# Modulation weights ahead of the constants, biases and prompt rows in a two-layer flow step

## The diff under test

The two conditioning vectors get a semaphore of their own (`cond_in`). On the queue, four modulation units go ahead of the shape constants and the biases, and the other four ahead of the prompt's rows. TensorE no longer waits for the constants at its start; in block 0 of layer 0 it waits for them at the fifth slice, where it now adds the biases. `ident` of the transposes lies in `kc`, the shape constants.

```diff
+BIAS_STEP = 4
@@ sync
-            sp.dma_start(condraw[:, 0, :], c_ctx.rearrange("(p c) -> p c", p=P)).then_inc(const_in.sem, 16)
-            sp.dma_start(condraw[:, 1, :], c.rearrange("o (p c) -> p (o c)", p=P)).then_inc(const_in.sem, 16)
-            sp.dma_start(kc[:, :], shape_k).then_inc(const_in.sem, 16)
-            sp.dma_start(brow[:, :], b_mod.rearrange("l (r n) -> (l r) n", n=256)).then_inc(const_in.sem, 16)
-            sp.dma_start(x[:, 0, :], x_prompt.rearrange("o p d -> (o p) d")).then_inc(x_in[0].sem, 16)
+            sp.dma_start(condraw[:, 0, :], c_ctx.rearrange("(p c) -> p c", p=P)).then_inc(cond_in.sem, 16)
+            sp.dma_start(condraw[:, 1, :], c.rearrange("o (p c) -> p (o c)", p=P)).then_inc(cond_in.sem, 16)
...
-                    for unit in early_units(0):
+                    for unit in early_units(0)[:BIAS_STEP]:
                         load(0, unit)
+                    sp.dma_start(kc[:, :], shape_k).then_inc(const_in.sem, 16)
+                    sp.dma_start(brow[:, :], b_mod.rearrange("l (r n) -> (l r) n", n=256)).then_inc(const_in.sem, 16)
+                    for unit in early_units(0)[BIAS_STEP:]:
+                        load(0, unit)
+                    sp.dma_start(x[:, 0, :], x_prompt.rearrange("o p d -> (o p) d")).then_inc(x_in[0].sem, 16)
                     sp.dma_start(x[:, 1:3, :], x_sample.rearrange("o (t p) d -> p (o t) d", p=P)).then_inc(x_in[1].sem, 16)
@@ tensor
-            pe.wait_ge(const_in.sem, 64)
             pe.wait_ge(cond_zero.sem, 3)
             pe.wait_ge(cond_ready.sem, 1)
...
-                if ch == 0:
+                if ch == (BIAS_STEP if l == 0 and b == 0 else 0):
+                    if l == 0 and b == 0:
+                        pe.wait_ge(const_in.sem, 32)
@@ scalar
-            act.wait_ge(const_in.sem, 64)
+            act.wait_ge(cond_in.sem, 32)
             act.wait_ge(cond_zero.sem, 3)
             act.activation(cond[:, :, 0:2], condraw[:, :, :].rearrange("p k c -> p c k"), ACT.Silu)\
                 .then_inc(cond_ready.sem, 1)
+            act.wait_ge(const_in.sem, 32)
@@ vector
-            dve.wait_ge(const_in.sem, 64)
+            dve.wait_ge(const_in.sem, 32)
@@ gpsimd
-            pool.wait_ge(const_in.sem, 64)
+            pool.wait_ge(const_in.sem, 32)
```

More of the change, by code:

```diff
@@ L581, in build @@
         gathered = [signal(f"gathered{i}", 16) for i in range(TILES)]
-        cond_zero, cond_ready = signal("cond_zero"), signal("cond_ready")
+        cond_in, cond_zero, cond_ready = signal("cond_in"), signal("cond_zero"), signal("cond_ready")
         rows_folded = signal("rows_folded", 1)
```

## What the kernel has to compute

```python
def modulation(cond, w_mod, b_mod):                       # w_mod (2, 1024, 6144), b_mod (2, 6144)
    m = jax.nn.silu(cond) @ w_mod + b_mod
    return jnp.split(m[:, None, :], 6, axis=-1)

def context_layer(x, c_ctx, p, l):                        # latent_layer: the same with c, and caches
    shift1, scale1, gate1, shift2, scale2, gate2 = modulation(c_ctx[None, :], p['w_mod'], p['b_mod'])
    h = x * (1 + scale1) + shift1
    ... = project(h, p['w_in'])                           # one matmul, 1024 columns in
    ...                                                   # three kinds of attention, @ w_out
    x = post_norm_residual(x, y, gate1, p['ln1_w'], p['ln1_b'])
    return channel_sublayer(x, shift2, scale2, gate2, p)  # top-2 of 32 SwiGLU experts, LayerNorm
```

## The kernel as it stood

| | |
|---|---|
| time, median of 3 | 1208.18 us |
| profiled execution, its own time | 1204.98 us |
| span of the profile | 1203.1 us |
| TensorE matmul busy | 1047.1 us (87%) |
| chain that ended last | TensorE 69%, DMA 17% |
| modulation slices, line 922 | 360 matmuls, 49.1 us busy |
| DMA, mean over the span | 286 GB/s |

### One profiled run, no edit

The page is one execution under the profiler, slowest core; times in us unless marked ns, Lnnn a source line. Parts: engine busy times, 40 slices in busy tenths (PEclk is TensorE's granted clock), DMA queues, the critical chain, the costliest instruction groups (busy, mean ns, idle before and its releaser), DMA issues.

```text
span 1203.1 us, 16527 instructions
## 1 busy us (share of the span) xinstructions
PE 1047.1 (87%) x6588; PEld 699.1 (58%) x6589; DVE 432.8 (36%) x1016; ACT 209.3 (17%) x524; POOL 181.7 (15%) x176
## 2 busy tenths in 40 slices
PE   4899999989979999887729999999896999998840
PEld 1766878568655555554328567775685655555420
DVE  0034545257741212100164344443686212211117
ACT  0322334100111111101102232421001111111000
POOL 0441020051111111101113000201312111111001
PEclk8899999999879999989859999999995999999985
DMA  8997222685999999999869312237858899999961
GB/s 353 249 270 238 70 84 71 226 293 241 348 419 418 419 419 419 418 420 419 331 210 320 106 67 80 103 112 281 320 213 340 332 416 419 419 418 419 412 260 60
DMA packets 102993, 343.83 MB, mean 286 GB/s; under 512 B 20530, under 2 KB 61538, under 8 KB 70404
## 3 DMA queue, kind: packets, MB, share of 16 engines
q1 hardware_dynamic: 88832, 316.58, 68.9%
q0 software_dynamic: 12352, 16.74, 4.6%
q10 hardware_dynamic: 1732, 9.45, 2.0%
HBM read 341.92 MB, written 26.16 MB: 306 GB/s over the span
## 4 chain that ended last, share of the span: by engine, by line
PE 69%; DMA 17%; DVE 4%; issue 4%; POOL 3%; ACT 2%; SPq 1%; POOLq 0%; DVEq 0%; ACTq 0%
PE ps L980 16%; PE ps L1254 15%; PE ps L973 8%; PE ps L1157 7%; PE ps L1278 7%; DMA ring<-in_exp_w_gate 5%; PE ps L1226 3%; DMA tables<-in_exp_w_gate 3%; DMA small<-in_exp_w_down 2%; DMA ring<-in_exp_w_down 2%; DMA ring<-in_w_mod 2%; PE ps L922 1%; PE ps L1073 1%; DMA arena<-token_rows,arena 1%; PE ps L1219 1%
## 5 line engine op out<-in xcount | busy, mean ns | idle before, releaser
L1254 PE MATMUL ps<-ring,arena 128*64 128x256 f32 x1488 | 211.0, 401 | 14.8 <-DMA ring<-in_exp_w_up 8.6
L980 PE MATMUL ps<-ring,arena 128*128 128x256 f32 (+1 forms) x960 | 200.1, 367 | 5.8 <-ACT arena L1488 5.8
L980 PEld LDWEIGHTS ps<-ring,arena 128*128 128x128 f32 x960 | 170.3, 195 | 28.7 <-issue 8.6
L1254 PEld LDWEIGHTS ps<-ring,arena 128*64 128x64 f32 x1488 | 129.7, 144 | 67.0 <-issue 26.2
L2050 DVE TENSOR_TENSOR arena<-arena,ps 128x256 f32<-128x256 f32 x32 | 13.5, 421 | 248.6 <-PE ps L1254 141.2
L973 PE MATMUL ps<-arena,ring 128*128 128x384 f32 x288 | 96.9, 490 | 0.7 <-ACT arena L1493 0.5
L1278 PE MATMUL ps<-ring,arena 128*64 128x512 f32 x304 | 80.3, 598 | 10.8 <-DMA ring<-in_exp_w_down 7.3
L1157 PE MATMUL ps<-ring,arena 128*128 128x256 f32 x384 | 87.9, 391 | 0.0
L1157 PEld LDWEIGHTS ps<-ring,arena 128*128 128x128 f32 x384 | 75.4, 198 | 10.8
L2236 POOL DMA_INDIRECT arena<-token_rows,arena x32 | 33.4, 1044 | 274.9 <-PE ps L1226 150.1
L1254 PE MATMUL ps<-arena 128*64 128x256 f32 x320 | 73.3, 382 | 1.9 <-DMA ring<-in_exp_w_up 1.7
(11 more groups left out here) (268 smaller groups left out, 1331.7 us busy)
## 6 DMA issues: line engine op xcount, KB each, us to landing
ring<-in_exp_w_up SPq DMA_DIRECT2D x51, 1024.0 KB, 24.2
ring<-in_exp_w_gate SPq DMA_DIRECT2D x46, 1024.0 KB, 22.6
ring<-in_w_mod SPq DMA_DIRECT2D x45, 1024.0 KB, 5.5
ring<-in_exp_w_down SPq DMA_DIRECT2D x40, 1024.0 KB, 27.3
ring<-in_w_in SPq DMA_DIRECT2D x24, 1024.0 KB, 13.3
arena<-in_exp_w_down SPq DMA_DIRECT2D x10, 1024.0 KB, 25.0
arena<-in_exp_w_gate SPq DMA_DIRECT2D x10, 1024.0 KB, 23.8
arena<-in_exp_w_up SPq DMA_DIRECT2D x10, 1024.0 KB, 25.2
```

Source lines behind the costliest of these rows:

```text
L980: mm = pe.matmul(out[:, 0:w], hT[:, ch, where * P:(where + 1) * P], unit(l, name)[:, ch, 0:w], start=(ch == 0), stop=(ch == CH - 1))
L1254: mm = pe.matmul(ps[64 * w:64 * w + 64, 2 * (i % 2) + kind, 0:FF], xgT[i % 2][:, ch, w * SLOTS:(w + 1) * SLOTS], weights[:, ch * FF:(ch + ...
```

## Forecast, written ahead of the run

The prediction took the first 46 us, where loads and TensorE take turns, as decisive: slices end 10.3 us later, less 1.0 us regained in the projection, so a 9.3 us delay reaches the end: 1217.5 us, range 1212.5 to 1221.0 us.

## Timing with the edit

The kernel now needs 0.7% more time.

The changed kernel takes 1217.11 us (median of 6 runs, 1213.33 to 1220.66) against 1207.93 us for the kernel before in the same comparisons (6 runs, 1205.51 to 1209.25). That is 9.2 us slower; the ratio is 1.007 with an interval of 1.0048 to 1.0091.

The account below looks back on a forecast made before the run.

Parts of the forecast that it names:

- Start of TensorE: Front of the kernel: TensorE waits for the prompt's rows and starts near 28.3 us, where the transposes ran at 8.74 us.
- Earlier SiLU and earlier first unit worth nothing: Front of the kernel: both gain nothing, since TensorE stands at the wait for the prompt's rows.
- The serial work behind the rows: After the prompt's rows land: transposes, eight slices and biases take 12.4 us, to 40.7 us, 10.3 us later than before.
- The time that would come back: First 32 projection matmuls: TensorE enters densely, 6.9 us instead of 8.96 us; gain up to 2.0 us, half counted.
- The delay goes through to the end: After the projection's start: a chain of TensorE work releases its own buffers, so the 9.3 us delay reaches the end.
- the experts' loads: Rival, expert stage: weight loads at some 419 GB/s absorb the delay, about 1207 us; chances within 0.3% 0.06, faster 0.03.

## Review

### Why the prediction was right on the time, and which terms were off

**The main cause.** TensorE takes its program in order. The change put the load of the prompt's rows behind 8 MB of modulation weights, but the transposes of these rows stayed the first thing in TensorE's program, ahead of the modulation that needs the weights. So TensorE stood still until 27.94 us (before: 8.74 us), and eight slices that had been hidden under the loads ran after them. The projection started at 46.04 us instead of 36.73 us, and the kernel took 1217.11 us instead of 1207.93 us. Three runs show it. With that one load moved in the kernel before, and nothing else, the time was 1218.41 us; with it moved ahead of the last four units in the changed kernel, 1206.7 us, no difference from the kernel before; with the loads as changed but the slices ahead of the transposes in TensorE's program, 1205.1 us, against 1207.99 us for the kernel before.

The Trainium skill says in "TensorE: Matmul & The Clock Gate", section "Step-by-step: what each phase is for", that matmuls stay in program order and only weight loads are pulled ahead. The trace agrees: with the same order of loads, the first slice ran at 7.57 us where the slices came first in the program, and no slice ran before 29.81 us in the changed kernel.

**Start of TensorE: held.** The prediction had the prompt's rows at about 28.3 us, on the grounds that the same bytes have to land first. It was 27.94 us.

**Earlier SiLU and earlier first unit worth nothing: held.** SiLU ran at 3.90 us instead of 6.52 us, and the chain goes past it.

**The serial work behind the rows: too large by 0.7 us.** The prediction added 1.94 us of transposes, a first slice at 1.93 us, seven at 1.06 us and biases at 1.12 us, 12.4 us in all; it was 11.75 us. The slices had been sized from rows in which each runs by itself, from its first start to its last end, and there the end of one is not overlapped by the next. Run in a row, the last three took 2.76 us, 0.92 us each. Against that, two slices ran at the slower pace and not one: their half slices are some 0.86 us apart until 33.17 us, and 0.43 us after. In the kernel before, four of the eight slices took 1.06 us and four 1.87 to 1.94 us; the prediction sized seven by the faster rows without a reason, and that six ran at that pace is in part luck. With the earlier start, the last slice ended at 39.69 us where 40.7 us was forecast, 9.3 us later than before (30.43 us) and not 10.3.

**The time that would come back: it did not.** The prediction took 1.0 us off, because TensorE, dense with slices, would enter the projection at its later rate. The first 32 projection matmuls took 9.18 us, against 8.96 us before; in the three other runs they took 8.76 to 9.15 us, so the 0.22 us is not put down to the change. The granted clock says why nothing came back. Stretches of the changed kernel (us, TensorE busy, its weight loads, VectorE, ScalarE, GpSimd, granted clock, DMA share, GB/s):

```profile
33.20:39.80 6.60, 6.45 (x68) 1.72 (x60) 0.00 (x0) 0.03 (x1) 0.01 (x1) 1.00 1.11 336
39.80:46.00 6.20, 2.09 (x32) 2.00 (x32) 0.00 (x0) 3.81 (x11) 6.20 (x8) 0.79 1.11 229
46.00:48.50 2.50, 2.46 (x6) 2.04 (x7) 0.00 (x0) 0.00 (x0) 2.50 (x4) 0.50 0.93 150
48.50:52.00 3.50, 3.50 (x14) 2.93 (x13) 0.00 (x0) 0.20 (x1) 3.50 (x5) 0.76 1.02 133
52.00:55.20 3.20, 3.20 (x17) 2.81 (x17) 0.00 (x0) 0.18 (x1) 0.32 (x1) 1.00 1.01 243
```

The slices end at the full clock (1.00, that is 2.4 GHz). Then ScalarE copies the rows out, TensorE turns them to columns, ScalarE scales the tokens, and TensorE works only 2.09 of 6.20 us; before the change it was 2.09 of 6.30 us. The prediction left this stage out between the slices and the projection. So the projection begins at 0.50, the 1.2 GHz level, as it did before (0.50 from 36.7 to 39.0 us). The Trainium skill ("TensorE: Matmul & The Clock Gate", section "What's actually happening") has it that the low clock is the default state and activity lifts it. The projection's rows agree, 0.50 in the first stretch and 1.00 in the third; the record of the first 27.9 us does not, as it reads 1.00 while TensorE stands still.

So two terms of about 1 us each were wrong in opposite directions: a delay of 10.3 us less 1.0 us was forecast, and one of 9.31 us with 0.22 us more in the first projection matmuls was found. That the time came out at 1217.11 us for a forecast of 1217.5 us is in part luck.

**The delay goes through to the end: held.** The prediction named the experts' loads, which run at some 419 GB/s, as what might absorb it. They did not: the delay was 9.5 us ahead of the experts of layer 0 (the transposes ahead of the output projection, 259.3 us to 268.8 us) and 9.8 us ahead of those of layer 1 (869.5 to 879.3 us). These loads fill places that TensorE's earlier work releases: the queue waited 150.9 us in all for places released by the experts' own matmuls (line 1258), and 151.6 us before (line 1254). So they came later by the same amount; the first of layer 0 was issued at 308.52 us before and at 318.05 us after, 9.5 us later:

```profile
308.52 3.78 SPq L839 DMA_DIRECT2D ring<-in_exp_w_gate  x2
```

```profile
318.05 3.78 SPq L837 DMA_DIRECT2D ring<-in_exp_w_gate  x2
```

### What to carry to other kernels

When loads are put in a new order, lay it beside the program of the engine that consumes them: a load may move behind others only if its first consumer moves behind theirs. The same order of loads made this kernel 9.2 us slower with the transposes first and 2.9 us faster with the slices first (medians; ratio 0.9979, interval 0.9968 to 0.999). An operand needed early need not be first, though: it costs nothing as long as the work it holds up can catch up before the last load, as with rows that landed near 18 us. And size work that will run in a row from rows in which it runs in a row.

### What was unexpected on the hardware

A full clock was lost between two dense stretches, though TensorE did not stand still. In the changed kernel it came out of 6.60 us of dense slices and biases at a granted clock of 1.00 (33.20 to 39.80 us) and, after 6.20 us in which it was busy for 2.09 us, met the projection at 0.50.

The granted clock reads 1.00 from 29.80 to 33.20 us of the changed kernel, yet its half slices there are some 0.86 us apart, and 0.43 us from 33.17 us on. Timeline, weight loads of the slices (four to a half slice):

```profile
30.67 0.20 PEld L924 LDWEIGHTS ps<-ring,cond 128*32 128x32 f32 x4 [0.66 <-issue]
31.52 0.20 PEld L924 LDWEIGHTS ps<-ring,cond 128*32 128x32 f32 x4 [0.66 <-issue]
32.38 0.20 PEld L924 LDWEIGHTS ps<-ring,cond 128*32 128x32 f32 x4 [0.66 <-issue]
33.17 0.12 PEld L924 LDWEIGHTS ps<-ring,cond 128*32 128x32 f32 x4 [0.60 <-issue]
...
33.60 0.12 PEld L924 LDWEIGHTS ps<-ring,cond 128*32 128x32 f32 x4 [0.31 <-issue]
```

In the kernel before, a slice takes 1.93 us both where the record reads 1.00 (at 11.10 us) and where it reads 0.52 (23.5 to 30.4 us). So at the start of these executions the pace of the matmuls says more than the clock's record.

With the slices first, the projection came up against the next load: the tokens were ready at 33.97 us (ScalarE's eight scalings, 2.90 us from 31.07 us), but its first weights landed at 34.54 us. Chain of this run:

```profile
8.84 25.70 DMA ring<-in_w_in
...
34.59 9.15 PE ps L984 x32
```

The queue was the limit there: with these loads, no order of TensorE's work would have started the projection before 34.54 us.
